# Hybrid GLA and RWKV-7 block with experts: waiting for pieces of a weight remainder, row loads on another queue, dummy products, gate tiles at the end of the last round

## The chip, the core and the metric

The kernel runs on one core of a Trainium2 chip. The metric is device time in microseconds of one execution. Engines: TensorE (PE in the rows, PEld for its weight loads), VectorE (DVE), ScalarE (ACT), GpSimd (POOL), SyncE (SP). TensorE's clock has two levels here, 1.2 and 2.4 GHz; the profile gives the granted clock of a stretch as a share of the higher one.

## What is computed

One decoder layer on 256 tokens of width 1024, in float32. With h = RMSNorm(x):

```
z = h @ w_in                                  # q, k, v, low rank, og | r, k, v, lora of RWKV | two gates
y_a = GLA(q, k, v, decay) normalised, * silu(og)
y_b = RWKV7(r, w, k, v, a, b) normalised, + bonus, * g
x = x + (sig(g_a) * (y_a @ w_branch_a) + sig(g_b) * (y_b @ w_branch_b)) @ w_out
x = x + MoE(RMSNorm(x))                       # 32 experts, top 4, clamped SwiGLU
out = RMSNorm(x)
```

Both mixers are causal recurrences over chunks of 64 tokens.

## The kernel before, in words

The mixers run in four rounds (`ITERS = 4`), each with one GLA head and four RWKV heads; then come the branch products (`ba`, `bb`), the output product, the router and the experts, two weight matrices each, streamed from memory.

**Weight blocks.** A block is 1024 x 256 of `w_in` (the order is `weight_blocks`, L71): per round rk, rr, rv, qk, gv, og, and after all rounds' blocks the gate blocks ga and gb of rounds 0 to 3, then wa, wb, wo. "rk2" below is the rk block of round 2. SP loads them in this order into a ring of three slots, each as soon as the last tile of the block three back is finished (L546 to L564). For all blocks but the gates a product of float32 precision is made of three faster ones: ScalarE rounds the block to `w_hi` (`split_hi`, L750, two buffers, so block n waits for the last tile of n - 2), POOL computes the remainder `w_lo` in four passes of two of the eight k slices each (`split_lo`, L688 to L697), and VectorE does so, in one operation, for rk0 and rv0 (`VECTOR_SPLITS`, L65 and L1357). The product is w_hi with hT_hi, w_hi with hT_lo, w_lo with hT_hi for each k (`project`, L1610). A tile is half a block (j = 0, 1), eight k steps; ahead of a tile's first step TensorE waits for the whole remainder of its block (`await_lo`, L474). Gate tiles are plain float32 products with `hT`, the sum of hT_hi and hT_lo, which POOL and VectorE make (`join`, L481) once og3's tiles are done.

**What sets the order.** Every engine runs its instructions in the order written; semaphores join them. Within a round TensorE's path is a recurrence with short products and answers from VectorE and ScalarE: transposes (tr), L, LL, X, levels i2 to i32 of a triangular inverse, Q and PT, then states (S), updates (U), GLA states and output (gS, go), norms, and the output y. Between these points TensorE does steps of the *next* round's tiles: `STEPS` (L59) says how many at each of the `POINTS`, `pieces` (L81) cuts the list of 52 tiles accordingly, and in the last round the point y takes all that is left (28 steps). ScalarE takes a finished tile out of PSUM at the same point (`take`) and splits the block two further on (L808).

**POOL's order** (L699 to L721) in round `it`: the remainders of gv and og of the next round, two eye copies for the next inverse (after the PT products), the remainders of rk, rr, rv two rounds on, `gla_end` (after the GLA rstd has come back through TensorE and ScalarE), the remainder of qk two rounds on, `rwkv_end` (after y_back of the next round), `bonus`.

**The end of a round.** y is filled; then the steps of point y; then y_sums (head sums of y squared), ScalarE's root, VectorE's reciprocal, `y_back` (L1690; in the next round's L stage, or for the last round at once), ScalarE's copy, POOL's `rwkv_end` which makes yB. TensorE waits for yA and yB before the first branch tile (L1967).

**The start.** SP loads x, then twelve small row loads, then the weights (L515 to L564). ScalarE squares x, takes the root, scales half of x (L768; VectorE the other half), splits blocks 0 and 1, and drains hT. VectorE, when hT_lo is done, builds the masks (L1335 to L1354), mixes the lora inputs, and makes rk0's remainder.

**The GLA norm** of a round: `gla_sums` on TensorE after state(2), ScalarE's `gla_root` after softplus, VectorE's reciprocal after five of the operations of `second_half`, TensorE's `gla_back` after update(3).

```python
def await_lo(eng, n):
    if blocks[n] in VECTOR_SPLITS:
        eng.wait_ge(w_lo_by_vector, VECTOR_SPLITS.index(blocks[n]) + 1)
    else:
        eng.wait_ge(w_lo_ready, KD // 2 * sum(b not in VECTOR_SPLITS for b in blocks[:n + 1]))
```

Of the kernel before, what the change touches and what calls it, by code (L numbers as in the profile page):

```python
# [16 lines left out]
P = 128  # L17
# [4 lines left out]
ITERS = 4  # L22
# [35 lines left out]
POINTS = ("prep", "tr", "L", "LL", "X", "i2", "i4", "i8", "i16", "i32", "pt", "s0", "u1", "s1", "u2", "s2", "u3", "y")  # L58
STEPS = (  # L59
# [8 lines left out]
LAST_BANKS = (6, 1)  # L68

# [11 lines left out]
def pieces():  # L81
# [4 lines left out]
    for it in range(ITERS):  # L86
        for point, count in zip(POINTS, STEPS[it]):
            if (it, point) == (ITERS - 1, POINTS[-1]):
                count = len(tiles) * KD - at
# [13 lines left out]
def fill_order():  # L103
# [26 lines left out]
    for it in range(ITERS):  # L130
# [40 lines left out]
        order.extend([("U", it, 2, 0), ("U", it, 2, 1)])  # L171
        more("u2")
        order.append(("S", it, 2))
        z(("ns", it))
# [8 lines left out]
        z(("vs", it))  # L183
    z(("vb", ITERS - 1))
    for m in range(KD):
        z(("ba", m))
        z(("bb", m))
# [23 lines left out]
def bass_hybrid_gla_rwkv7_moe_block(  # L211
# [8 lines left out]
    with ExitStack() as ctx:  # L220
# [293 lines left out]
        def _(sp):  # L514
            sp.dma_start(xs[:, :, :], x[0].rearrange("(a p) d -> p a d", p=P)).then_inc(x_in, 16)  # L515
            rows = [
                (R_MIXG, 8, norm_mix_g[0]), (R_W0, 8, rwkv_w0[0]), (R_A0, 8, rwkv_a0[0]), (R_KK, 8, rwkv_k_k[0]),
                (R_KA, 8, rwkv_k_a[0]), (R_RK, 8, rwkv_r_k[0].rearrange("h n -> (h n)")), (R_LNW, 8, rwkv_ln_w[0]),
                (R_LNB, 8, rwkv_ln_b[0]), (R_MU, 26, rwkv_mu[0]), (R_GB, 4, gla_gate_bias[0]), (R_NG, 2, gla_norm_g[0]),
                (R_FFN, 8, norm_ffn_g[0]),  # L520
            ]
            for r0, n, src in rows:
                sp.dma_start(prow[r0:r0 + n, :], src.rearrange("(r c) -> r c", c=P)).then_inc(rows_in, 16)
# [104 lines left out]
        def _(pool):  # L628
# [77 lines left out]
            for it in range(ITERS):  # L706
                split_lo("gv", it + 1)
                split_lo("og", it + 1)
                if it + 1 < ITERS:
                    inverses_start(it + 1)  # L710
                split_lo("rk", it + 2)
                split_lo("rr", it + 2)
                if it + 2 == ITERS:
                    join(pool, 0)
# [44 lines left out]

# [282 lines left out]
        def _(dve):  # L1042
# [209 lines left out]
            def round_(it):  # L1252
# [47 lines left out]
                if n:  # L1300
                    key_rstds(n)
# [938 lines left out]
```

## Time and profile before

| | us |
|---|---|
| median of 3 runs | 1493.51 (1490.66 to 1494.28) |
| the profiled execution, its own time | 1492.24 |
| its span, first to last instruction | 1489.9 |
| mean granted clock of TensorE in it | 0.977 |

"Busy" is the time in which an engine had an instruction in flight. A bracket behind an instruction gives the time that its engine sat idle just before it and what released it.

### The profile page before, as it was taken

How to read it: one execution, taken by the hardware profiler on the slowest of the kernel's cores; microseconds unless marked ns; L12 is line 12 of the kernel's file. 1: busy time of each engine (PE TensorE's matmuls, PEld its weight loads, DVE VectorE, ACT ScalarE, POOL GpSimd, SP SyncE). 2: the span in 40 equal slices, each digit the busy share in tenths (PEclk: the TensorE clock that was granted, in tenths of full speed). 3: DMA queues.
4: the chain of work that ended last, by engine and by line, in shares of the span. 5: the costliest groups of instructions: out<-in, count | busy, mean ns of one | idle time of the engine just before them, and what ended most of it. 6: DMA issues, size and time to landing. Idle time of an engine off the chain costs nothing.

```text
span 1489.9 us, 23264 instructions
## 1 busy us (share of the span) xinstructions
PE 1338.8 (90%) x9559; PEld 742.3 (50%) x9559; DVE 484.6 (33%) x987; ACT 315.2 (21%) x571; POOL 187.4 (13%) x169
## 2 busy tenths in 40 slices
PE   4989999989979999999899988988999899889986
PEld 4978788877868863333333323323333233323332
DVE  5646565654301132232222222221222122213222
ACT  4553546545120031011010001000100010001001
POOL 2663554712020000000000000000000000000000
PEclk8999999999989999999999999999999999999998
DMA  5431212211236979999999999999999999999993
GB/s 174 142 114 59 86 59 86 87 58 58 72 128 244 331 287 411 389 427 426 426 423 427 426 425 423 427 426 423 424 426 427 424 425 427 426 423 425 426 426 144
DMA packets 92277, 457.65 MB, mean 307 GB/s; under 512 B 7451, under 2 KB 57731, under 8 KB 59411
## 3 DMA queue, kind: packets, MB, share of 16 engines
q1 hardware_dynamic: 92179, 456.19, 76.0%
q8 instruction: 81, 1.33, 0.4%
q14 instruction: 17, 0.14, 0.0%
HBM read 455.12 MB, written 1.05 MB: 306 GB/s over the span
## 4 chain that ended last, share of the span: by engine, by line
PE 48%; DMA 39%; DVE 7%; issue 2%; ACT 2%; POOL 1%; SPq 0%; DVEq 0%; PEldq 0%
DMA w1s<-in_expert_w_dram 39%; PE pair L2094 15%; PE bank L1634 7%; PE bank L2139 4%; PE pair L1634 4%; PE bank L1975 2%; PE pair L1975 2%; PE pair L1770 1%; PE bank L1770 1%; PE bank L2012 1%; PE pair L2012 1%; PE bank L2057 1%; POOL w_lo L696 1%; DVE u L1103 1%; PE bank L2090 1%
## 5 line engine op out<-in xcount | busy, mean ns | idle before, releaser
L2094 PE MATMUL pair<-w1s,xg 128*64 128x512 f32 x2048 | 483.3, 607 | 72.1 <-DMA w1s<-in_expert_w_dram 62.1
L2094 PEld LDWEIGHTS pair<-w1s,xg 128*64 128x64 f32 x2048 | 141.1, 137 | 351.7 <-issue 252.5
L2139 PE MATMUL bank<-w2s,actT 128*64 128x512 f32 x1024 | 227.0, 595 | 0.0
L2139 PEld LDWEIGHTS bank<-w2s,actT 128*64 128x64 f32 x1024 | 70.7, 137 | 139.9 <-issue 139.9
L696 POOL TENSOR_TENSOR w_lo<-wring,w_hi 128x512 fp32r<-128x512 f32 (+1 forms) x96 | 126.2, 1348 | 90.3 <-ACT w_hi L758 90.3
L1492 DVE TENSOR_SCALAR ehot<-headones,same 128x128 fp32r<-128x128 f32 x33 | 9.4, 286 | 391.8 <-PE pair L2094 391.8
L1538 DVE TENSOR_TENSOR xs<-xs,pair 128x512 f32<-128x512 f32 x124 | 79.4, 681 | 114.5 <-PE pair L2181 114.5
L1005 ACT ACTIVATE work<-work 128x512 f32<-128x512 f32 x32 | 20.2, 632 | 452.0 <-DVE work L1513 452.0
L1503 DVE SCALAR_TENSOR_TENSOR eo_lo<-bank,slot_gate,eo_hi 128x512 fp32r<-128x512 f32 x32 | 24.0, 750 | 192.4 <-ACT eo_hi L1014 192.4
L1014 ACT ACTIVATE eo_hi<-bank,slot_gate 128x512 fp32r<-128x512 f32 x32 | 22.0, 688 | 288.3 <-PE bank L2139 288.3
L1634 PE MATMUL bank<-hT_hi,w_hi 128*128 128x256 f32 x184 | 59.2, 322 | 16.2 <-POOL w_lo L696 11.7
L1634 PE MATMUL bank<-hT_hi,w_lo 128*128 128x256 f32 x184 | 55.3, 301 | 0.0
L1634 PE MATMUL bank<-hT_lo,w_hi 128*128 128x256 f32 x184 | 54.9, 299 | 0.0
L2057 PE MATMUL bank<-sel,h_hi 128*128 128x256 f32 x140 | 39.3, 311 | 12.6 <-PE pair L2094 11.9
L2057 PEld LDWEIGHTS bank<-sel,h_hi 128*128 128x128 f32 x140 | 28.3, 202 | 41.1 <-issue 40.2
L1634 PEld LDWEIGHTS bank<-hT_hi,w_hi 128*128 128x128 f32 x184 | 38.5, 209 | 20.5 <-issue 14.7
L758 ACT ACTIVATE w_hi<-wring 128x2048 fp32r<-128x2048 f32 (+1 forms) x26 | 47.9, 1845 | 3.6 <-DMA wring<-in_w_in_dram 3.6
L1634 PE MATMUL pair<-hT_hi,w_hi 128*128 128x256 f32 (+1 forms) x160 | 46.7, 292 | 1.3 <-POOL w_lo L696 1.3
L1634 PE MATMUL pair<-hT_hi,w_lo 128*128 128x256 f32 (+1 forms) x160 | 45.2, 283 | 0.0
L1634 PE MATMUL pair<-hT_lo,w_hi 128*128 128x256 f32 (+1 forms) x160 | 44.7, 279 | 0.0
L1634 PEld LDWEIGHTS bank<-hT_lo,w_hi 128*128 128x128 f32 x184 | 38.7, 210 | 0.5 <-issue 0.5
L1634 PEld LDWEIGHTS bank<-hT_hi,w_lo 128*128 128x128 f32 x184 | 38.3, 208 | 0.0
(443 smaller groups left out, 1830.3 us busy)
## 6 DMA issues: line engine op xcount, KB each, us to landing
w1s<-in_expert_w_dram SPq DMA_DIRECT2D x128, 2048.0 KB, 24.4
w2s<-in_expert_w_dram SPq DMA_DIRECT2D x124, 1024.0 KB, 23.1
wring<-in_w_in_dram SPq DMA_DIRECT2D x29, 1024.0 KB, 5.3
wring<-in_w_in_dram SPq DMA_DIRECT2D x8, 512.0 KB, 4.7
wring<-in_w_branch_a_dram SPq DMA_DIRECT2D x4, 1024.0 KB, 6.4
wring<-in_w_branch_b_dram SPq DMA_DIRECT2D x4, 1024.0 KB, 5.3
wring<-in_w_out_dram SPq DMA_DIRECT2D x4, 1024.0 KB, 7.8
w2s<-in_expert_w_dram SPq DMA_DIRECT2D x2, 2048.0 KB, 21.1
```

The lines of the kernel that those rows point to most:

```text
L696: pool.tensor_tensor(lo[:, k:k + 2, :], slot[:, k:k + 2, :], hi[:, k:k + 2, :].bitcast(F32), ALU.subtract).then_inc(w_lo_ready, 1)
L758: act.activation(hi, slot, ACT.Copy).then_inc(w_hi_ready, 1)
L1014: act.activation(eo_hi[:, :], banks[5][:, :], ACT.Copy, scale=slot_gate[:, 0:1]).then_inc(eo_hi_ready, 1)
L1503: dve.scalar_tensor_tensor(out=eo_lo[:, :], in0=banks[5][:, :], scalar=slot_gate[:, 0:1], in1=eo_hi[:, :].bitcast(F32), op0=ALU.mult, op1= ...
L1538: return dve.tensor_tensor(acc[:, n, 512 * h:512 * h + 512], acc[:, n, 512 * h:512 * h + 512], banks[bank + h][:, :], ALU.add)
L1634: last = pe.matmul(o, w[:, k, cols], h[:, k, :], start=first, stop=end_)
L1770: last = pe.matmul(view(name, 4, CH)[tok[h], i - 4 * hh, :], mats[left][tok[h], i, :], mats[right][tok[h], i, :], start=True, stop=True)
L1975: last = pe.matmul(view(name, T), w[:, k, P * (m % 2):P * (m % 2) + P], src[:, k, :], start=(k == 0), stop=(k == KD - 1))
L2012: last = pe.matmul(view(name, T), gates[:, k, P * tt:P * tt + P], w[:, k, :], start=(k == 0), stop=(k == KD - 1))
L2057: last = pe.matmul(o[:, k, :], h[:, tt, f0:2 * P * part + 2 * P:2], sel[:, tt, :, :].rearrange("p e s -> p (e s)"), start=(tt == 0 and h i ...
L2094: last = pe.matmul(banks[1 + j // 2][64 * (j % 2):64 * (j % 2) + 64, :], x[:, k, :], w1s[:, k, 512 * j:512 * j + 512], start=False, stop=( ...
L2139: last = pe.matmul(banks[5][64 * dh:64 * dh + 64, :], actT[:, 2 * q + b, 64 * half:64 * half + 64], w2[:, f, 512 * dh:512 * dh + 512], sta ...
```

## The change

- `STEPS`: round 0 starts with 57 steps instead of 48; round 2 has 0, 6, 8 at s0, u1, s1 instead of 9, 0, 0; the last round has fewer at most points, 6 at y, and two new points: vs behind y_sums (6), vb behind y_back (16). The sums are 150, 93, 83, 90 (before 141, 93, 78, 104).
- A tile waits for its block's `w_hi` alone; the j = 0 tile waits for piece k // 2 of the remainder ahead of the third product of each even k. VectorE's remainders are cut in four.
- The twelve row loads go to ScalarE's queue, behind a preload of the root's table and ahead of its first wait. VectorE scales both halves of x.
- TensorE does 10, 6 and 4 dummy 128x128 products into bank 3: ahead of the rows' transpose, ahead of hT's, and behind it.
- `gla_sums` and the reciprocal come ahead of u2 and of `second_half`; ScalarE's `gla_root` ahead of u2's tiles and softplus.
- The joins come earlier: VectorE's ahead of the GLA states, POOL's ahead of splits that are empty in that round. Two of VectorE's GLA products come ahead of the levels, then one per level instead of two.
- The last round's branch products wait for yA ahead of the first ba tile and for yB ahead of the first bb tile.

```diff
 STEPS = (
-    (48, 4, 4, 4, 2, 5, 5, 5, 5, 5, 6, 8, 8, 8, 8, 6, 6, 4),
-    (0, 4, 4, 4, 2, 5, 5, 5, 5, 5, 6, 8, 8, 8, 8, 6, 6, 4),
-    (0, 4, 4, 4, 2, 5, 5, 5, 5, 5, 6, 9, 0, 0, 8, 6, 6, 4),
-    (0, 4, 4, 4, 2, 4, 4, 4, 4, 4, 6, 6, 6, 6, 6, 6, 6, 4),
+    (57, 4, 4, 4, 2, 5, 5, 5, 5, 5, 6, 8, 8, 8, 8, 6, 6, 4, 0, 0),
+    (0, 4, 4, 4, 2, 5, 5, 5, 5, 5, 6, 8, 8, 8, 8, 6, 6, 4, 0, 0),
+    (0, 4, 4, 4, 2, 5, 5, 5, 5, 5, 6, 0, 6, 8, 8, 6, 6, 4, 0, 0),
+    (0, 3, 3, 3, 2, 4, 4, 4, 4, 4, 4, 4, 4, 5, 5, 4, 5, 6, 6, 16),
 )
...
-        def await_lo(eng, n):
+        def await_lo(eng, n, k):
             if blocks[n] in VECTOR_SPLITS:
-                eng.wait_ge(w_lo_by_vector, VECTOR_SPLITS.index(blocks[n]) + 1)
+                eng.wait_ge(w_lo_by_vector, KD // 2 * VECTOR_SPLITS.index(blocks[n]) + k // 2 + 1)
             else:
-                eng.wait_ge(w_lo_ready, KD // 2 * sum(b not in VECTOR_SPLITS for b in blocks[:n + 1]))
+                eng.wait_ge(w_lo_ready, KD // 2 * sum(b not in VECTOR_SPLITS for b in blocks[:n]) + k // 2 + 1)
...
-            for r0, n, src in rows:
-                sp.dma_start(prow[r0:r0 + n, :], src.rearrange("(r c) -> r c", c=P)).then_inc(rows_in, 16)
...
+            act.preload_act_table(ACT.Sqrt)
+            for r0, n, src in rows:
+                act.dma_start(prow[r0:r0 + n, :], src.rearrange("(r c) -> r c", c=P)).then_inc(rows_in, 16)
             act.wait_ge(x_in, 16)
...
-            act.wait_ge(rstd_ready, 1)
-            act.activation(xn[:, 0, :], xs[:, 0, :], ACT.Copy, scale=stat[:, 4:5]).then_inc(xn_ready, 1)
             split_hi(0)
...
                 more("s1")
+                gla_root(it)
                 more("u2")
                 if n:
                     softplus(n)
-                gla_root(it)
...
-            dve.tensor_scalar(xn[:, 1, :], xs[:, 1, :], stat[:, 5:6], None, ALU.mult).then_inc(xn_ready, 1)
+            for tt in range(NT):
+                dve.tensor_scalar(xn[:, tt, :], xs[:, tt, :], stat[:, 4 + tt:5 + tt], None, ALU.mult).then_inc(xn_ready, 1)
...
                 if n:
                     key_rstds(n)
+                if it + 2 == ITERS:
+                    join(dve, 1)
                 gla_state(it, 0)
...
                 update(it, 2)
+                await_drained(dve, ("ns", it))
+                dve.reciprocal(roots[:, 16:18], roots[:, 16:18]).then_inc(gla_rstd, 1)
                 halves_of = second_half(n) if n else iter(())
...
+            def keep_warm(n):
+                for _ in range(n):
+                    pe.matmul(banks[3][:, 0:P], ident[:, :], ident[:, :], start=True, stop=True)
...
                 if k0 == 0:
                     begin(name)
                     if n < split_blocks:
-                        await_lo(pe, n)
+                        pe.wait_ge(w_hi_ready, n + 1)
...
+                        if m == 2 and j == 0 and k % 2 == 0:
+                            await_lo(pe, n, k)
...
                 update(2)
+                gla_sums(it)
                 more("u2")
                 state(2)
-                gla_sums(it)
...
                 more("y")
                 y_sums(it)
+                more("vs")
...
             y_back(ITERS - 1)
-            pe.wait_ge(yA_ready, ITERS)
-            pe.wait_ge(yB_ready, ITERS)
+            for tile, first, stop in PIECES[ITERS - 1, "vb"]:
+                project(*tile, first, stop)
             for m in range(KD):
-                for key, kind, src in (("ba", "wa", yA), ("bb", "wb", yB)):
+                for key, kind, src, done in (("ba", "wa", yA, yA_ready), ("bb", "wb", yB, yB_ready)):
+                    if m == 0:
+                        pe.wait_ge(done, ITERS)
```

With the new steps these blocks begin here: rk2 at the first step of pt in round 0, rv2 at the third of u2, qk2 at the fifth of u3; gv2 at the third of LL in round 1, rk3 at the fourth of pt, qk3 at the second of y; gv3 at the second of X in round 2; ga0 at the first of u1 in round 2; gb3 at the first of vb.

## Rows read from the trace of the kernel before

**Rows 1.** Stretch of the experts: us, each engine's busy time, PEclk, DMA share, GB/s

```profile
692.00:1489.00 797.00, 705.22 (x3218) 251.55 (x3216) 193.90 (x415) 82.01 (x169) 0.00 (x0) 0.99 0.98 413
```

**Rows 2.** Chain that ended last, around the first branch products: start, us, what

```profile
436.13 6.10 issue
442.23 9.81 PE bank L1975 x32
452.04 6.91 PE pair L1975 x32
```

**Rows 3.** The same chain, from the start to round 0's first tiles

```profile
0.72 5.08 DMA xs<-in_x_dram
...
18.09 0.33 DVE before L1335
...
32.06 2.21 DVE w_lo L1361
...
34.32 7.48 PE bank L1634 x48
...
81.74 1.81 ACT w_hi L758
...
83.62 6.12 POOL w_lo L696 x4
...
89.88 8.69 PE bank L1634 x48
98.57 5.68 PE pair L1634 x48
```

**Rows 4.** Timeline of the start, ScalarE and VectorE: start, us, instruction

```profile
8.03 1.28 ACT L766 ACT_TABLE_LOAD   x1
...
9.92 1.15 ACT L768 ACTIVATE yA<-xs,stat 128x1024 f32<-128x1024 f32 x1 [0.31 <-DVE stat L1068]
9.92 0.75 DVE L1070 TENSOR_SCALAR yA<-xs,stat 128x1024 f32<-128x1024 f32 x1
```

**Rows 5.** Timeline of POOL, rounds 0 and 1

```profile
144.30 0.61 POOL L655 COPY mT<-eye 128x512 f32<-128x512 f32 x1 [18.52 <-PE pair L1804]
...
145.50 4.96 POOL L696 TENSOR_TENSOR w_lo<-wring,w_hi 128x512 fp32r<-128x512 f32 x4
...
179.82 1.33 POOL L662 TENSOR_TENSOR og<-og,gx 128x512 f32<-128x512 f32 x1 [2.98 <-ACT gx L840]
181.26 2.52 POOL L665 TENSOR_SCALAR yA<-og,pcol 128x256 f32<-128x256 f32 x2
...
196.01 1.28 POOL L681 TENSOR_TENSOR ys<-ys,ysd 128x512 f32<-128x512 f32 x1 [7.08 <-ACT ysd L850]
...
202.92 11.59 POOL L696 TENSOR_TENSOR w_lo<-wring,w_hi 128x512 fp32r<-128x512 f32 x8
```

**Rows 6.** Timeline of TensorE, instructions behind its longer idle times in the rounds

```profile
127.87 0.68 PE L1770 MATMUL bank<-mT,mN 64*64 64x64 f32 x16 [2.27 <-DVE mT L1283]
...
175.76 0.55 PE L1634 MATMUL bank<-hT_hi,w_hi 128*128 128x256 f32 x1 [3.36 <-POOL w_lo L696]
...
208.47 0.36 PE L1632 MATMUL bank<-w_hi,hT_hi 128*128 128x256 f32 x1 [2.19 <-POOL w_lo L696]
...
329.13 0.69 PE L1819 MATMUL pair<-Ss,PTs 64*64 64x64 f32 x8 [2.62 <-DVE Ss L1216]
330.66 5.83 PE L1634 MATMUL bank<-hT,wring 128*128 128x256 f32 x16 [0.83 <-issue]
...
435.04 1.09 PE L1674 MATMUL pair<-ident,roots 128*64 128x128 f32 x16 [1.57 <-DVE roots L1332]
```

**Rows 7.** TensorE's waits up to 545 us: us in total, times, longest

```profile
PE pair L1948 <- DVE roots L1322: 2.5, 2, 1.5
```

**Rows 8.** Timeline of ScalarE, round 0, the root for the GLA norm

```profile
172.28 1.28 ACT L835 ACT_TABLE_LOAD   x1
173.58 0.26 ACT L835 ACTIVATE roots<-bank,epsc 128x2 f32<-128x2 f32 x1
```

More of the change, by code:

```diff
@@ L183, in fill_order @@
         z(("vs", it))
+        more("vs")
     z(("vb", ITERS - 1))
+    more("vb")
     for m in range(KD):
@@ L710, in _ @@
                     inverses_start(it + 1)
+                if it + 2 == ITERS:
+                    join(pool, 0)
                 split_lo("rk", it + 2)
                 split_lo("rr", it + 2)
-                if it + 2 == ITERS:
-                    join(pool, 0)
                 split_lo("rv", it + 2)
@@ L758, in split_hi @@
                 act.activation(hi, slot, ACT.Copy).then_inc(w_hi_ready, 1)
+            rows = [
+                (R_MIXG, 8, norm_mix_g[0]), (R_W0, 8, rwkv_w0[0]), (R_A0, 8, rwkv_a0[0]), (R_KK, 8, rwkv_k_k[0]),
+                (R_KA, 8, rwkv_k_a[0]), (R_RK, 8, rwkv_r_k[0].rearrange("h n -> (h n)")), (R_LNW, 8, rwkv_ln_w[0]),
+                (R_LNB, 8, rwkv_ln_b[0]), (R_MU, 26, rwkv_mu[0]), (R_GB, 4, gla_gate_bias[0]), (R_NG, 2, gla_norm_g[0]),
+                (R_FFN, 8, norm_ffn_g[0]),
+            ]
+            act.preload_act_table(ACT.Sqrt)
+            for r0, n, src in rows:
+                act.dma_start(prow[r0:r0 + n, :], src.rearrange("(r c) -> r c", c=P)).then_inc(rows_in, 16)
             act.wait_ge(x_in, 16)
@@ L946, in round_ @@
                 y_root(it)
+                more("vs")
             for j in range(2):
@@ L968, in _ @@
             y_rstd_back(ITERS - 1)
+            for tile, _, stop in PIECES[ITERS - 1, "vb"]:
+                if stop == KD:
+                    take(*tile)
             def split_biases():
@@ L1275, in round_ @@
                 products, moved = gla_products(it), shift_steps(n) if n else iter(())
+                for _ in itertools.islice(products, 2):
+                    pass
                 for lev, nth in zip(LEVELS[1:], range(len(LEVELS))):
@@ L1287, in round_ @@
                             pass
-                        for _ in itertools.islice(products, 2):
+                        for _ in itertools.islice(products, 1):
                             pass
@@ L1309, in round_ @@
                 state(it, 1)
-                if it + 2 == ITERS:
-                    join(dve, 1)
                 if n:
@@ L1320, in round_ @@
                     pass
-                await_drained(dve, ("ns", it))
-                dve.reciprocal(roots[:, 16:18], roots[:, 16:18]).then_inc(gla_rstd, 1)
                 update(it, 3)
@@ L1360, in _ @@
                 hi, lo, slot = w_parts(n)
-                dve.tensor_tensor(lo, slot, hi.bitcast(F32), ALU.subtract).then_inc(w_lo_by_vector, 1)
+                for k in range(0, KD, 2):
+                    dve.tensor_tensor(lo[:, k:k + 2, :], slot[:, k:k + 2, :], hi[:, k:k + 2, :].bitcast(F32),
+                                      ALU.subtract).then_inc(w_lo_by_vector, 1)
             shift(0)
@@ L1894, in round_ @@
                 y_sums(it)
+                more("vs")
             def gla_scores(it):
```

19 lines of the change are left out of this document (8 added, 11 removed).

## Prediction, written before the changed kernel was seen

> **What bounds the kernel now.** I read the stretches first, then the chain that ended last, then TensorE's idle time before single instructions, then the engines that release it. The experts' stretch has its DMA at 98% [rows 1]; there only the start counts. Nearly all edits lie ahead of it, in the mixers (0 to 501 us). There TensorE works almost without a break; the chain is its own matmuls, with a 6.10 us hole before the branch products [rows 2]. So the mixers last as long as TensorE's work plus its holes plus the stretches at the lower clock (1.2 GHz; granted 2.4 otherwise). The price of that clock is in the rows: 48 products took 8.69 us right after a hole, 5.68 us the next time [rows 3]; 32 instructions 9.81 us after a hole of 6.10, then 6.91 [rows 2]. So a hole of 3 us or more costs some 2.9 us beyond itself. Expert loads are issued behind branch tiles of TensorE, so what the mixers gain should arrive at the end 1 to 1. No work disappears: 416 steps before and after. A split step is three products, 5.68 / 16 = 0.355 us [rows 3]; a gate step is 2 instructions, 6.91 / 16 = 0.432 us [rows 2].
>
> **The start.** The first remainder by VectorE ends at 34.27 and TensorE starts then [rows 3]. Ahead of it VectorE's chain runs without a pause from the constants at 18.09, behind x's landing (0.72 + 5.08), the squares and a table load of 1.28 us at 8.03 [rows 3, 4]. The change preloads that table (-1.28), scales both halves of x on VectorE (two of about 0.75 instead of ScalarE's 1.15 beside one [rows 4]), and issues the first weight load ahead of the twelve row loads. A second 1 MB load then runs beside x; no row shows that for x, so it can cost 0 to 5.08 us (another x); I take 1, since a load issued first should mostly be served first. With ScalarE's first split earlier too, I take 1.5 us for the constants. TensorE then waits for one quarter of 2.21 us, which saves 1.7. Start: -3.2. The dummies shorten the first tile if they raise the clock, but that tile ends long before VectorE's chain; they run in idle time and I cost them at nothing (all twenty in the path would be 20 x 2 x 0.2 = 8 us).
>
> **Round 0's first tiles.** rr of round 1 waits for its split (81.74) and four POOL passes (6.12), then takes 8.69 [rows 3]. Now two products go at once and the rest follow a quarter of 6.12, or 1.53 us, apart; after the last quarter 4 + 24 products remain, 28 x 0.118 = 3.3 us, where 48 took 8.69: -5.4, or -2.7 at the lower clock; I take -4.8. Nine more steps come here, 9 x 0.355 = +3.2. With the start: -3.2 - 4.8 + 3.2 = **-4.8** when the transposes begin.
>
> **Nine steps ahead: new waits.** Weight blocks now begin nine steps earlier in every round, and POOL's order is unchanged.
> - rk2 begins right behind the PT products. POOL copies two eyes and begins the remainder 1.2 us after them; passes of 4.96 / 4 = 1.24 [rows 5]. The first lands 2.6 us behind PT, the next at 3.9 and 5.1: six steps end at 5.8 instead of 2.1. **+3.7**.
> - rv2's wait of 3.36 [rows 6] and its slow clock (2.9) go, since its split comes earlier: **-6.3**.
> - qk2 begins four steps into u3, 2.8 us behind the GLA rstd's transposes. POOL first does two of gla_end's operations, which begin after ScalarE's copy; from that copy to the end of the first pass are 1.33 + 2.52 + 1.24 us [rows 5], and ScalarE is some 2.4 us behind the transposes. First piece at 7.5: **+4.5**.
> - gv2 begins two steps into LL of round 1, about 10.7 us behind y_sums. POOL's rwkv_end follows y_back in the L stage; from its start to the remainder's are 202.92 - 196.01 = 6.9 us [rows 5], first piece 16.4 us behind y_sums: **+5.7**. The old wait, 2.19 [rows 6], goes with what follows it: -4.3.
> - By the same rows: rk3 three steps into pt (reached 1.1 behind PT, pieces at 2.6 and 3.9) **+2.2**; qk3 in y (reached 5.9 behind the transposes, pieces at 7.5 and 8.7) **+2.3**; gv3 in X of round 2 (reached 13.0 behind y_sums, piece at 16.4) **+3.4**.
> Clock for these (2.9 after the long ones, about 1 after the short): +9.0, between 0 and 17.
>
> **Smaller edits.** VectorE's shifts held up TensorE by 2.27 [rows 6]; two of the scalings behind them move ahead of the loop and POOL's pass falls elsewhere: -2.0 in round 0, -1.0 in round 2. The sums for the GLA norm move ahead of u2, so the reciprocal no longer waits behind VectorE's second half; queued behind its new wait are that half and the states. Two waits go: -2.5 [rows 7]. VectorE's join stands ahead of the GLA states: 2.62 + 0.83 of waiting and 5.83 instead of 16 x 0.216 = 3.46 for the gate products [rows 6] go, **-5.9**; queued behind the join are the GLA states, which TensorE needs only after ranks and key_back. POOL's join moves past splits that are empty in that round: nothing.
>
> ScalarE's root now precedes softplus, so it loads tables twice more per round. The row: a load of 1.28 at 172.28, the next operation at 173.58, no pause [rows 8]. The copy that POOL waits for comes 2.6 later, which is in the 2.4 above. The Trainium skill (ScalarE: Activation LUTs, "What ACT_TABLE_LOAD costs") gives 1.28 us for the load and another 1.38 for a drain, 2.66 for every switch; by that, qk2's and qk3's first pieces would each come 2.8 us later, and the sum would be some 5 us worse.
>
> **The last round.** 14 gate steps leave it (14 x 0.432 = -6.05); round 2 does these in place of nine split steps (+6.05 - 3.2 = +2.85), whose +3.2 is counted in round 0: **-3.2**. Before, 28 steps stood ahead of y_sums, 12.1 us; then TensorE waited 1.57 [rows 6] and 6.10, and ran at the low clock for 2.9 more [rows 2]. Now 6 steps stand ahead, 6 cover the root, 16 cover POOL's rwkv_end (16 x 0.432 = 6.9 against 6.1), and ba's first tile (3.5) needs yA alone. All three go: **-10.6**. The cover is thick: even with ScalarE changing tables for gate tiles (two loads, 2.6 us), yB comes before ba's first tile ends. wb's first block loads after the 12th of these steps, over 8 us before it is used.
>
> **Sum.** -4.8 + 3.7 - 6.3 + 4.5 + 5.7 - 4.3 + 2.2 + 2.3 + 3.4 + 9.0 - 2.0 - 1.0 - 2.5 - 5.9 - 3.2 - 10.6 = -9.8. The profiled execution took 1492.24 us (span 1489.9), 1.3 below the median of 1493.51; by it 1482.4, by the median 1483.7. I say **1482**.
>
> **Rivals.**
> - *POOL's pieces come in time.* The six new waits (21.8) and their clock (9.0) do not appear: 1482 - 31 = 1451; with half of them 1466. For: each tile may begin on its split alone. Against: POOL's order and the rows of its passes. 8%.
> - *Little is left.* POOL's passes take 1.53 us beside VectorE instead of 1.24 [rows 3, 5], in six waits of about two pieces +3.5, and the clock costs its upper bound, +8: 1486 to 1494, mostly within 0.3% (4.5 us, about what a measurement of this kernel tells from no change). 18%.
> - *Table switches pause.* If each of the two added loads in rounds 0 and 1 held ScalarE for a second 1.28, POOL's copy would come 2.6 later in each: +5, 1487. Against: no pause in [rows 8]. 4%. The drain of the Trainium skill's section above is this rival.
> - *Slower.* POOL's in-order queue becomes the bound of rounds 0 to 2: each remainder begins behind eyes, gla_end or rwkv_end while TensorE stands on it in order, and the lateness runs on from tile to tile. Price: six waits with clock of 31 must exceed 31 + 9.8 + 4.5 = 45 us, 7.5 each instead of 5. Decided where a first piece lands over 8 us after TensorE's arrival. Then 1499. For: gv2 already shows 5.7. Against: between waits POOL has holes of 7 us [rows 5]. 5%.
> - *Hidden anyway.* The expert stream, at 98% [rows 1], would take what the mixers give. Against: its loads wait for branch tiles. 1493. 3%.
>
> **Numbers.** The forecast, 1474 to 1489, has 62%; the first rival in full or half 8, little left 18, table pauses 4, slower 5, hidden 3; a quarter of little left still lies under 1489. The range 1466 to 1492 leaves out the full first rival, the slower one and the tail of the third. Faster by over 0.3% 0.78, within 0.17, slower 0.05.
>
> **What would show it.** The 6.10 hole before the first branch product gone, and its tile at 0.216 per instruction; the hole before rk of round 0 shorter, rr's 4.54 gone; new holes before rk2, qk2, gv2, gv3, each released by POOL's remainder, with the clock falling behind them; y_sums of round 0 some 4 us earlier, and most of that lead gone after round 1. I am wrong if those holes are missing, if the branch products begin less than 5 us earlier, or if the experts do not move along.

## The result, and the profile after

The changed kernel takes 1488.30 us, the median of 12 runs (1483.67 to 1494.18); the kernel before, on the same chip, 1492.12 (12 runs, 1490.66 to 1494.95). The ratio is 0.997, 95% interval 0.9958 to 0.9981. A repeat on another chip gave 1487.32 against 1493.32, ratio 0.9958 (0.9945 to 0.9971). So the change gives 4 to 6 us, where 10 to 11 were forecast. The profiled execution took 1483.67 (span 1481.5). It is the fastest of the 12; that is the first thing to keep in mind when reading it.

The first transposes of rounds 0 to 3 and the first output product cut the mixers into stretches. The timeline of TensorE, changed kernel (start, us, instruction):

```profile
103.62 0.60 PE L1735 MATMUL pair<-ident,AR 128*128 128x128 f32 x4
...
188.71 0.64 PE L1735 MATMUL pair<-ident,AR 128*128 128x128 f32 x4
...
276.95 0.63 PE L1735 MATMUL pair<-ident,AR 128*128 128x128 f32 x4
...
358.18 0.63 PE L1735 MATMUL pair<-ident,AR 128*128 128x128 f32 x4
...
491.95 1.35 PE L2034 MATMUL bank<-wring,gates 128*128 128x256 f32 x5 [1.04 <-DVE gates L1389]
```

In the kernel before the same five stand at 104.10, 187.69, 268.71, 351.27 and 501.43. The mixers end 9.5 us earlier; the rest takes 989.6 us instead of 988.5, so only 1.1 us of the gain is lost in the experts. The profiled execution alone would have looked like a forecast come true.

The same view, the instructions behind the new waits, and then the end of the mixers in the chain that ended last (answers to [rows 2, 6]):

```profile
143.73 0.39 PE L1653 MATMUL pair<-hT_hi,w_lo 128*128 128x256 f32 x1 [2.24 <-POOL w_lo L689]
...
181.26 0.58 PE L1653 MATMUL bank<-hT_hi,w_lo 128*128 128x256 f32 x1 [4.06 <-POOL w_lo L689]
...
204.46 0.58 PE L1651 MATMUL bank<-w_lo,hT_hi 128*128 128x256 f32 x1 [5.61 <-POOL w_lo L689]
...
238.24 0.39 PE L1653 MATMUL bank<-hT_hi,w_lo 128*128 128x256 f32 x1 [1.18 <-POOL w_lo L689]
...
274.65 0.39 PE L1653 MATMUL pair<-hT_hi,w_lo 128*128 128x256 f32 x1 [1.20 <-POOL w_lo L689]
...
292.73 0.58 PE L1651 MATMUL pair<-w_lo,hT_hi 128*128 128x256 f32 x1 [3.32 <-POOL w_lo L689]
```

```profile
428.56 7.10 PE pair L1653 x32
435.66 6.91 PE bank L1997 x32
```

These are rk2, qk2, gv2, rk3, qk3 and gv3, in the places that the prediction named, 17.6 us in all, each released by a piece of POOL's remainder. (Between the later pieces of rk2, rk3 and qk3 TensorE stands for another 0.26 to 0.29 us at a time.) The gate steps now run straight into the branch products: no hole of 6.10, and 32 instructions take 6.91 at once, not 9.81.

The start looks different from the forecast. Timelines of TensorE, VectorE and POOL, changed kernel:

```profile
10.44 0.44 PE L1607 MATMUL bank<-ident,prow 104*128 104x104 f32 x1 [2.44 <-DMA prow<-in_norm_ffn_g_dram]
10.66 2.81 PE L1601 MATMUL bank<-ident 128*128 128x128 f32 x12
13.27 1.06 PE L1616 MATMUL bank<-ident,yA 128*128 128x128 f32 x4
...
33.37 3.57 DVE L1369 TENSOR_TENSOR w_lo<-wring,w_hi 128x512 fp32r<-128x512 f32 x4
44.76 2.50 DVE L1369 TENSOR_TENSOR w_lo<-wring,w_hi 128x512 fp32r<-128x512 f32 x4 [7.81 <-ACT w_hi L751]
...
34.55 6.01 POOL L689 TENSOR_TENSOR w_lo<-wring,w_hi 128x512 fp32r<-128x512 f32 x4 [16.16 <-ACT w_hi L751]
```

Three things show. The rows are transposed at 10.44, when their last load lands (7.98 before). Six dummies (12 instructions) then stand for 2.81 us ahead of hT's transposes. And VectorE's first four quarters take 3.57 us, partly beside POOL's pass; its second four, with POOL idle, take 2.50.

### The profile page after: what moved, and what is told of

Read it like the earlier page. It is cut to its first block, busy times and chain, and to the rows that moved or that the text cites. A ratio compares the mean times of both kernels' runs of the same rounds, so it can differ in the third digit from the quotient of the medians.

```text
span 1481.5 us, 23353 instructions
## 1 busy us (share of the span) xinstructions
PE 1344.1 (91%) x9599; PEld 747.9 (50%) x9599; DVE 479.2 (32%) x994; ACT 320.6 (22%) x575; POOL 183.7 (12%) x169
## 4 chain that ended last, share of the span: by engine, by line
PE 48%; DMA 41%; DVE 4%; POOL 2%; issue 2%; ACT 1%; ACTq 0%; SPq 0%; DVEq 0%; PEldq 0%; POOLq 0%
DMA w1s<-in_expert_w_dram 41%; PE pair L2116 14%; PE bank L1653 5%; PE pair L1653 4%; PE bank L2161 4%; PE pair L1997 2%; PE bank L1997 2%; PE pair L1789 2%; PE bank L1789 2%; PE bank L2034 1%; PE pair L2034 1%; PE bank L2079 1%; POOL w_lo L689 1%; PE pair L1651 1%; PE bank L2112 1%
## 5 line engine op out<-in xcount | busy, mean ns | idle before, releaser
L1009 ACT ACTIVATE work<-work 128x512 f32<-128x512 f32 x32 | 20.2, 632 | 452.8 <-DVE work L1522 452.8
L1653 PE MATMUL bank<-hT_hi,w_hi 128*128 128x256 f32 x176 | 54.1, 308 | 2.3 <-DVE hT_lo L1084 2.3
L1653 PE MATMUL pair<-hT_hi,w_lo 128*128 128x256 f32 (+1 forms) x168 | 48.3, 287 | 4.3 <-POOL w_lo L689 4.3
L1653 PE MATMUL bank<-hT_lo,w_hi 128*128 128x256 f32 x176 | 51.2, 291 | 0.0
L1653 PE MATMUL pair<-hT_hi,w_hi 128*128 128x256 f32 (+1 forms) x168 | 50.4, 300 | 0.0
L1653 PEld LDWEIGHTS bank<-hT_hi,w_hi 128*128 128x128 f32 x176 | 35.5, 202 | 4.3 <-issue 3.5
L2079 PE MATMUL bank<-sel,h_lo 128*128 128x256 f32 x140 | 36.2, 289 | 0.6 <-DVE h_lo L1434 0.6
```

Of the source, the lines that this page charges most:

```text
L1653: last = pe.matmul(o, w[:, k, cols], h[:, k, :], start=first, stop=end_)
L2079: last = pe.matmul(o[:, k, :], h[:, tt, f0:2 * P * part + 2 * P:2], sel[:, tt, :, :].rearrange("p e s -> p (e s)"), start=(tt == 0 and h i ...
```

## The experiments

Each is the changed kernel or the kernel before with one edit, timed beside the kernel before. In the expectations of "Where executions differ" and of "The end", "theory A" and "theory B" are two readings of one fact: the median stands 4.6 us above the profiled execution.

**Where executions differ.** The changed kernel again, unaltered.

> The changed kernel once more. In the execution shown the branch products end and the first out product begins at 491.95 (501.43 before) and the rest takes 989.55 (988.5 before); that execution is 4.6 us below the median of its kernel. Theory A, the mixers vary: in an execution near the median of 1488 the first out product begins at 495 to 498, with stretches at the lower clock or longer holes behind POOL's pieces that the shown execution does not have, and the rest stays at 989 to 990. Theory B, the experts vary or take it back: the first out product begins at 491 to 493 again and the rest takes 992 to 996. If this profiled execution is again at 1484 with 492 and 989.5, nothing is told apart but that the profiled executions are near the fast end.

Median 1487.32. Its profiled execution took 1500.5, the slowest of all, so that it shows what differs at its largest. Timeline of TensorE, the five marks and the wait ahead of rk2:

```profile
107.30 0.60 PE L1735 MATMUL pair<-ident,AR 128*128 128x128 f32 x4
...
147.41 0.39 PE L1653 MATMUL pair<-hT_hi,w_lo 128*128 128x256 f32 x1 [2.23 <-POOL w_lo L689]
...
198.70 0.63 PE L1735 MATMUL pair<-ident,AR 128*128 128x128 f32 x4
...
291.83 0.63 PE L1735 MATMUL pair<-ident,AR 128*128 128x128 f32 x4
...
373.68 0.63 PE L1735 MATMUL pair<-ident,AR 128*128 128x128 f32 x4
...
507.45 1.78 PE L2034 MATMUL bank<-wring,gates 128*128 128x256 f32 x7 [1.04 <-DVE gates L1389]
```

The first output product comes 15.5 us later than in the first execution, the rest takes 990.9: theory A, the mixers vary. Two stretches of 10 us behind rk2 (us, each engine's busy time, granted clock, DMA share, GB/s), first of the first execution, then of this one:

```profile
140.00:150.00 10.00, 7.23 (x109) 6.06 (x104) 2.05 (x6) 3.38 (x7) 8.78 (x9) 1.00 0.29 97
150.00:160.00 10.00, 9.87 (x81) 7.93 (x80) 3.27 (x9) 5.48 (x10) 2.30 (x2) 1.00 0.02 4
```

```profile
140.00:150.00 10.00, 7.03 (x126) 6.08 (x125) 3.28 (x7) 4.93 (x7) 5.09 (x6) 0.97 0.33 107
150.00:160.00 10.00, 10.00 (x48) 7.48 (x48) 1.34 (x4) 3.26 (x7) 5.96 (x5) 0.50 0.01 2
```

The wait was the same, 2.24 and 2.23. In one execution the granted clock stays at 1.00 (2.4 GHz); in the other it is 0.50 (1.2 GHz) for the next 10 us. From PT of round 0 to the GLA norm's sums that costs 6.0 us; behind rk3's wait (1.18 and 1.17) it happens again and costs 6.2. The start makes the rest, 3.7 at the transposes:

```profile
34.16 1.36 DVE L1097 SCALAR_TENSOR_TENSOR ul<-dsh,pcol,zl 128x256 f32<-128x256 f32 x1
35.45 5.70 DVE L1369 TENSOR_TENSOR w_lo<-wring,w_hi 128x512 fp32r<-128x512 f32 x4
...
33.96 6.03 POOL L689 TENSOR_TENSOR w_lo<-wring,w_hi 128x512 fp32r<-128x512 f32 x4 [15.71 <-ACT w_hi L751]
```

Here POOL began first, and three of VectorE's four quarters run beside it, at 1.67 to 1.68 us from one to the next instead of 0.62; the last, behind POOL's end at 39.99, takes 0.68.

**POOL's order.**

```diff
-                split_lo("gv", it + 1)
+                if it == 0:
+                    split_lo("gv", it + 1)
                 split_lo("og", it + 1)
+                split_lo("rk", it + 2)
                 if it + 1 < ITERS:
                     inverses_start(it + 1)
                 if it + 2 == ITERS:
                     join(pool, 0)
-                split_lo("rk", it + 2)
                 split_lo("rr", it + 2)
                 split_lo("rv", it + 2)
-                gla_end(it)
                 split_lo("qk", it + 2)
+                gla_end(it)
+                split_lo("gv", it + 2)
                 rwkv_end(it)
```

> The change with POOL's list reordered: rk's remainder of round it+2 ahead of the two eyes for the inverses, qk's ahead of the GLA norm's last two operations, gv's ahead of the RWKV norm's last operations; nothing else differs. Theory A and my prediction's step on new waits (POOL's pieces come late, 17.6 us of holes by the trace after, with the clock behind them): the holes of 2.24, 4.06, 5.61, 1.18, 1.20 and 3.32 us shrink to 5 us or less in all, the first out product begins at 472 to 480 and the time is 10 to 20 us below the changed kernel's, 1468 to 1478. What is moved back in POOL's list is late next: the eyes by 5 us, the norms' ends by 5 us each. Rival, the holes only move: TensorE waits the same time in other places (the inverses' first product, the norm's transposes), and the time is within 4 us of the changed kernel's. Rival, the experts hide it: the first out product comes earlier by 10 us or more and the time stays at 1485 to 1489.

1462.91 (1460.26 to 1463.43), ratio 0.9791 (0.9778 to 0.9804): 30 us below the kernel before and below all that the theory allowed. None of the six waits is left; between 104 us and the end of the mixers the clock is 1.00, and the runs lie within 3.2 us of each other. Against the changed kernel in the same comparison (1487.32) that is 24 us; 17.6 of them are the waits; the rest I put down to the clock behind them.

**rk alone.** Only the line of rk moved.

> The change with one line of POOL's list moved: rk's remainder of round it+2 ahead of the two eyes for the inverses; qk's and gv's stay where the change has them. Between the two executions of the changed kernel that were looked at, 15.5 us differ in the mixers: 3.7 at the start (VectorE's four quarters beside POOL's first pass, 3.57 against 5.70), 6.0 between rk2 and the GLA norm's sums and 6.2 between rk3 and those, both at the lower clock behind waits of the same length (2.24 and 1.18) after which the other execution kept its clock. Theory, the clock behind the short waits: with rk's waits gone both stretches stay at the full clock in every execution; the waits' own 3.9 us go and 0 to 12 of clock, so the median is 1477 to 1483 and the runs lie within 6 us of each other, but for the start. Rival, it only moves: TensorE comes to qk2 and gv2 sooner and waits longer there, within 2 us of the changed kernel's 1488. Rival, the clock falls there anyway: 1484, spread as wide as before.

1481.68 (1479.78 to 1485.87), ratio 0.9926 (0.9912 to 0.994): inside the theory's range. Gone are the waits of rk2 and rk3, and the stretch from the head sums to the GLA norm's takes 20.2 us in both rounds, the value of the better execution. The runs still spread by 6 us.

**The nine steps moved back.** In the list of steps 57 becomes 48 in round 0, and the 0 at s0 of round 2 becomes 9; first on the changed kernel, then on that with POOL's new order.

> The change with nine split steps moved back: 48 instead of 57 in round 0's preparation, 9 instead of 0 at s0 of round 2; every weight block is then begun nine steps later in rounds 0 to 2, as in the kernel before. My prediction puts +21.8 us of waits and +9.0 of clock on the nine steps, less 10.6 of old waits that they end (rv2's 3.36 with its clock, gv2's 2.19 with its clock): undone, the time is 10 to 20 us below the changed kernel's, 1468 to 1478, and the holes are those of the kernel before (3.36 at rv2, 2.19 ahead of gv2). Rival, the nine steps are about neutral since the change's own order needs them (a block that is begun later leaves less work to cover the vector engine's operations in round 2): within 4 us of the changed kernel's. Rival, hidden by the experts: mixers shorter by 10 us, time the same.

1478.85, ratio 0.9913 (0.9894 to 0.9931), 8.5 below the changed kernel in the same comparison, a little less than expected, with a wait that nobody had expected. Timelines of POOL, VectorE and TensorE:

```profile
167.70 5.44 POOL L689 TENSOR_TENSOR w_lo<-wring,w_hi 128x512 fp32r<-128x512 f32 x4 [8.51 <-ACT w_hi L751]
...
169.30 0.17 DVE L1323 RECIPROCAL roots<-roots 128x2 f32<-128x2 f32 x1 [3.88 <-ACT roots L835]
...
170.29 1.73 DVE L1173 SCALAR_TENSOR_TENSOR AR<-kk,cm 128x512 f32<-128x512 f32 x1
172.06 1.64 DVE L1174 TENSOR_TENSOR AR<-u,cc 128x512 f32<-128x512 f32 x1
173.73 1.64 DVE L1175 TENSOR_TENSOR aa<-kk,aa 128x512 f32<-128x512 f32 x1
175.40 0.60 DVE L1221 SCALAR_TENSOR_TENSOR Ss<-Ss,wend,bank 128x64 f32<-128x64 f32 x2
...
176.15 0.34 PE L1838 MATMUL bank<-Ss,PTs 64*64 64x64 f32 x1 [4.56 <-DVE Ss L1221]
```

VectorE stands 3.88 us on the moved root of the GLA norm, and then its second half runs beside POOL at 1.64 to 1.73 an operation. In the changed kernel the same three take:

```profile
170.12 0.69 DVE L1173 SCALAR_TENSOR_TENSOR AR<-kk,cm 128x512 f32<-128x512 f32 x1
170.85 0.69 DVE L1174 TENSOR_TENSOR AR<-u,cc 128x512 f32<-128x512 f32 x1
171.57 0.69 DVE L1175 TENSOR_TENSOR aa<-kk,aa 128x512 f32<-128x512 f32 x1
```

> The kernel with POOL's list reordered (1462.9) and the nine split steps moved back (48 in round 0's preparation, 9 at s0 of round 2). With nine steps back and the change's POOL order (the run before) two new holes of 4.56 us stood ahead of the state products of rounds 0 and 1: VectorE waits for the GLA norm's sums, then its second half runs at 1.64 us an operation beside POOL instead of 0.69. Theory, the nine steps cover VectorE's chain and POOL's order does not change that: the holes of 4.56 are there again and the time is 8 to 14 us above 1462.9, at 1471 to 1477. Rival, the nine steps only cover POOL's late pieces, which come in time now: within 2 us of 1462.9. My prediction held the nine steps for a net cost of 20 us with POOL's old order; with POOL in time it would give them -10.6 (the two old waits with their clock), 1473.

1483.49, ratio 0.9929 (0.9913 to 0.9944): 20 us slower than with the nine steps, more than all three values. Waits of 3.61 ahead of the state products in rounds 0 and 1, of 1.8 to 2.8 ahead of the inverses, each on VectorE, and the clock behind them. So the nine steps forward cost 8.5 us with POOL's old order and gain 20 with the new one. Which of VectorE's operations lose their cover, one by one, stays open.

**The pieces.** Every split tile waits for its whole remainder:

```diff
                     if n < split_blocks:
-                        pe.wait_ge(w_hi_ready, n + 1)
+                        await_lo(pe, n, KD - 2)
...
-                        if m == 2 and j == 0 and k % 2 == 0:
-                            await_lo(pe, n, k)
```

> The change with every split tile waiting for its whole remainder at its start, as in the kernel before; all else as changed. Theory, by the steps of the prediction: in rr of round 1 the gain of 5.4 goes; at the six new waits TensorE begins after the last piece, 3.7 us behind the first, and has some 22 products of 0.118 left instead of about 6, so each costs 1.9 more, 11 in all; the first tile by VectorE about 1; the holes are now 6 to 9 us long, so the clock falls behind all of them: 1 to 12 more. Time 1504 to 1518. Rival, the pieces matter little since the products only stand in front of the next tile's wait: 1488 to 1496.

1526.67, ratio 1.0227 (1.0211 to 1.0243). The theory's sign, above its range. The first three of the six waits:

```profile
156.96 0.55 PE L1651 MATMUL pair<-hT_hi,w_hi 128*128 128x256 f32 x1 [6.41 <-POOL w_lo L689]
...
199.00 0.55 PE L1651 MATMUL bank<-hT_hi,w_hi 128*128 128x256 f32 x1 [8.04 <-POOL w_lo L689]
...
226.31 0.55 PE L1649 MATMUL bank<-w_hi,hT_hi 128*128 128x256 f32 x1 [9.58 <-POOL w_lo L689]
```

Each of the six is 4.0 us longer, 24 together, and the first product behind each runs at 0.55, the lower clock. Waiting by piece is worth 38 us in this kernel.

**The end.** The kernel before with only the last round's gate steps (6, 6 and 16) and the wait for yA alone.

> The kernel before with one part of the change: 28 gate steps of the last round spread as 6 at y, 6 behind y_sums and 16 behind y_back, and the first branch tile waiting for yA alone. My prediction's step on the last round gives -10.6 us (1.57 and 6.10 of holes and 2.9 of the lower clock), all of it arriving at the end: 1480 to 1483. Theory A (the mixers' gain counts 1 to 1): the same, first out product at 491 and experts at 988 to 990. Theory B (the experts take back part of what the mixers gain): first out product at 491, experts at 992 to 995, time at 1484 to 1488.

1482.58, ratio 0.9923 (0.9911 to 0.9936): -10.7, where -10.6 was forecast. In the profiled execution (1486.1, the slowest of the five) the stretch from round 3's transposes to the first output product is 10.3 us shorter than before; that product stands at 492.96, and the rest takes 990.7 us. So the gain arrives at the end, but for some 2 us by which the rest differs from one execution to another. This part alone is faster than the whole change.

**The start, in three edits on the kernel with POOL's new order.** Row loads back on SP's queue behind x:

> The kernel with POOL's list reordered (1462.9), its twelve row loads back on SP's queue behind x, as in the kernel before. In the change the rows' transposes began at 10.4 to 11.6 instead of 7.98 and VectorE's first remainder of hT at 15.1 to 16.6 instead of 13.94, although x was scaled earlier (8.5 to 10.0 instead of 9.9 to 11.1). Theory, the row loads land later on ACT's queue: the rows' transposes are back at 8.0, hT_lo begins at 13.0 to 13.5, the first remainder of rk by VectorE starts 1.5 to 2.5 us earlier and the time falls by as much, 1460.5 to 1461.5. Rival, the pass by POOL beside VectorE sets the end of rk's remainder (POOL starts at 32.5 whatever the rows do): within 1 us of 1462.9. Rival, x or the first weight load lands later behind twelve small loads: no change or 1 us slower.

1459.32, ratio 0.9765 (0.975 to 0.978), 3.6 us less; hT_lo begins at 13.92 (15.13 in the kernel with POOL's new order alone). More than expected, as VectorE comes to its quarters earlier and meets less of POOL's pass (4.66 instead of 5.71). The edit moves the rows to the other queue and ahead of the first weight load at once, so it does not tell which of the two made them late. VectorE's first remainder ahead of the last three mask levels:

```diff
             for k in range(len(LEVELS)):
+                if k == 3:
+                    split_by_vector(*VECTOR_SPLITS[0])
```

> The kernel with POOL's list reordered (1462.9), VectorE's first remainder of rk (four quarters) moved ahead of the last three of its six mask levels and of the lora shift, so that it starts as ScalarE's split ends (27.7) or a little later and is through before POOL's pass begins at 32.5. Theory, the two engines' passes slow each other (1.43 us a quarter beside POOL, 0.62 alone): the quarters take 2.5 us in all, the wait ahead of rk's first remainder product shrinks from 7.29 to about 2, and the time falls by 4 to 5.5 us: 1457 to 1459. What is late next: the lora shift by 2.5 us, needed by the ranks, some 20 us later. Rival, the slow passes are VectorE's own (four short passes cost 5.7 wherever they stand): the quarters take 5 to 6 again and the gain is 2 us or less. Rival, lost behind it: rr's remainder by POOL or the roots are late next and the gain is gone when the transposes begin, 1462 to 1463.

1455.31, ratio 0.9738 (0.9723 to 0.9753). Timelines of VectorE and POOL:

```profile
30.47 2.50 DVE L1348 TENSOR_TENSOR w_lo<-wring,w_hi 128x512 fp32r<-128x512 f32 x4
...
35.97 1.40 DVE L1097 SCALAR_TENSOR_TENSOR ul<-dsh,pcol,zl 128x256 f32<-128x256 f32 x1
...
35.40 6.23 POOL L689 TENSOR_TENSOR w_lo<-wring,w_hi 128x512 fp32r<-128x512 f32 x4 [17.46 <-ACT w_hi L753]
```

The quarters are at 2.50, and now it is the lora shift that runs beside POOL (1.40 instead of 0.48), where nothing waits for it. The mixers end 4.3 us earlier in the profiles, as expected; the medians differ by 7.6. No dummies:

> The kernel with POOL's list reordered (1462.9) without the twenty dummy products. My prediction costed them at nothing, since the first tile ends before VectorE's chain. Theory: 1462 to 1464, the first remainder product of rk at the same time. Rival, the dummies raise the clock for the first tiles: without them the first tiles take twice as long and the time is 2 us or more above, 1465. Rival, they hold up the rows' transposes: 1 to 2 us faster without, 1461.

1457.29, ratio 0.9762 (0.9747 to 0.9777): my theory, that they cost nothing, is wrong by 5 us. The timelines of TensorE, VectorE and POOL:

```profile
11.03 0.41 PE L1609 MATMUL bank<-ident,prow 104*128 104x104 f32 x1 [11.03 <-DMA prow<-in_norm_ffn_g_dram]
11.23 1.06 PE L1618 MATMUL bank<-ident,yA 128*128 128x128 f32 x4
...
31.34 2.49 DVE L1371 TENSOR_TENSOR w_lo<-wring,w_hi 128x512 fp32r<-128x512 f32 x4
...
33.66 5.05 POOL L689 TENSOR_TENSOR w_lo<-wring,w_hi 128x512 fp32r<-128x512 f32 x4 [15.78 <-ACT w_hi L753]
```

hT's transposes follow the rows' at once, and VectorE is through, but for 0.2 us, before POOL starts.

**The GLA norm moved back**, on POOL's new order.

> The kernel with POOL's list reordered (1462.9), the sums for the GLA norm, their root and their reciprocal back behind the third state step as in the kernel before. My prediction put the move at -2.5 us, two waits of 1.00 and 1.50 ahead of the transposes. Theory, as predicted: those two waits are back and the time is 1464 to 1467. Rival, the move costs: VectorE stood behind the sums for 2.08 to 3.88 us ahead of its second half, which made the state products late by 3.6 to 4.6 in the kernels with nine steps fewer; without that VectorE is ahead everywhere and the time falls, 1458 to 1462. Rival, hidden: within 1 us.

1464.64, ratio 0.9804 (0.9789 to 0.9819), 1.7 us slower; the intervals overlap, so the size is not shown. In the trace a wait of 1.42 ahead of the norm's transposes is back in round 1, and one of 0.40 in round 0; the longer one of before, 1.50 in round 2 [rows 7], is not.

**The start in the changed kernel itself.** First without dummies, then with all three edits of the start.

> The change without its twenty dummy products. On the reordered kernel their loss gave 5.6 us: six of them stood for 1.9 to 2.8 us between the rows' transposes and hT's, and VectorE's quarters, earlier by that, were through (2.49 us) before POOL's pass slowed them (5.71). Theory, the same here, less what the changed kernel's late pieces take back: hT_lo begins 13.4 to 13.7, the transposes of round 0 begin 3 to 6 us earlier than in the median execution, and the time is 1482 to 1485 (median 1488 with them). Rival, the later waits take it all back (POOL's list does not move with the start): within 1.5 us of 1488. Rival, the clock: without dummies the waits fall so that the clock drops in more stretches, 1488 or above.

1488.53, ratio 0.9958 (0.9945 to 0.9971): the rivals, -6.0 against the kernel before, as in the repeat. In the profiled execution (1489.82) the transposes of round 0 begin at 100.77, 2.9 us earlier than in the first execution, and the lead is gone behind rk2 and rk3 (clock 0.60 in 140 to 150 us, 0.74 in 240 to 260).

> The change with its start mended three times: no dummies, row loads on SP's queue, VectorE's first remainder ahead of the last mask levels; POOL's order as in the change. Theory, the start explains the miss: my forecast of 1482 had -3.2 for the start and -4.8 for the sum when round 0's transposes begin; mended, the transposes begin at 97 to 98.5 (104.1 before), 1.5 to 2 us better than forecast, and the time is 1478 to 1483. Rival, the clock behind the short waits (6 us each where it falls) explains as much: it is still 1483 to 1488, with a spread of 6 us or more. Rival, POOL's late pieces take the lead back: its holes grow by 2 us or more each and the time is 1484 to 1488.

1484.03 (1479.45 to 1488.57), ratio 0.9937 (0.9917 to 0.9957), where the kernel before took 1494.5 on this chip: -10.5. The transposes begin at 98.88. The absolute time lies above the theory's range and in that of the clock's rival, whose spread of 6 us or more came too; as a difference to the kernel before it is the forecast's. The third rival did not come: the six blocks wait as long as in the changed kernel (2.23, 4.06, 5.61, 1.17, 1.20, 3.32).

**Both together**, POOL's order and the start:

> The kernel with POOL's list reordered (1462.9) with both edits at the start: the row loads back on SP's queue (1459.3 alone) and VectorE's first remainder of rk ahead of the last mask levels (1455.3 alone). Theory, the two are gains of different causes (rows that land late; two engines' passes side by side), but both act on the same first remainder: the early quarters wait for ScalarE's split (28.5 there, 26 to 28 with the rows on SP's queue), so part of it adds: 1452 to 1455. Rival, they add in full: 1451.7 or less. Rival, the quarters wait for ScalarE's split alone and the rows no longer matter: 1455 to 1456.

> The best so far (1454.5: POOL's list reordered, rows on SP's queue, VectorE's first remainder early) without the dummies. Theory, the dummies behind the rows' transposes now stand in idle time, since with the rows on SP's queue they run at 8.2 to 10.1, before x is scaled: within 1 us of 1454.5. Rival, the lower clock: without dummies the first tiles run at the lower clock longer and it is 1 to 3 us slower. Rival, they still cost: 1451.5 to 1453.5.

1454.48, ratio 0.9737 (0.9724 to 0.975), and without the dummies 1455.03, ratio 0.9738 (0.9725 to 0.9751): 38 to 39 us below the kernel before, 33 below the changed one. The edits at the start overlap (8 us together, where the medians give 3.6, 7.6 and 5.6 alone, 17 in sum), and with the rows on SP's queue the dummies stand in idle time.

## Why the prediction was right and wrong

Stretches against the kernel before, in us. The forecast's column has its terms without the 9.0 for the clock, the GLA norm's -2.5 shared over three rounds.

| Stretch | forecast | first execution | repeat | no dummies | start mended |
|---|---|---|---|---|---|
| start, to the transposes of round 0 | -4.8 | -0.5 | +3.2 | -3.3 | -5.2 |
| to round 1 | -0.9 | +1.5 | +7.8 | +4.8 | +2.1 |
| to round 2 | +5.1 | +7.2 | +12.1 | +11.4 | +9.0 |
| to round 3 | -1.5 | -1.3 | -0.7 | +0.3 | -1.2 |
| to the first output product | -16.7 | -16.4 | -16.4 | -15.1 | -16.4 |
| clock, in the three rows of the rounds | +9.0 | | | | |
| sum | -9.8 | -9.5 | +6.0 | -1.9 | -11.6 |

**The step that failed is the start**, "-3.2", with "they run in idle time and I cost them at nothing". It can be read at the transposes of the roots in round 0's preparation, behind TensorE's first tiles. Timelines of TensorE: the kernel before, the first execution of the changed kernel, the repeat:

```profile
77.50 1.09 PE L1674 MATMUL bank<-ident,roots 128*64 128x128 f32 x16 [1.69 <-DVE roots L1152]
```

```profile
78.62 1.98 PE L1693 MATMUL bank<-ident,roots 128*64 128x128 f32 x16 [3.65 <-DVE roots L1157]
```

```profile
82.36 1.97 PE L1693 MATMUL bank<-ident,roots 128*64 128x128 f32 x16 [3.65 <-DVE roots L1157]
```

They come 1.1 and 4.9 us later, not 3.2 earlier. From them to the transposes of round 0 it is 26.60 us before, then 25.00 and 24.94: the -1.6 that the prediction had there (-4.8 + 3.2). So the stretch misses its -4.8 by 4.3 and 8.0 us, and all of it lies ahead of the roots. The mechanism, a quarter instead of a whole remainder, was there; in the first execution it saved 1.6, where 1.7 was forecast. But the masks of VectorE, the "constants" of the prediction, begin at 19.58 (20.75 in the repeat), later than the 18.09 of before and not 1.5 earlier.

Three things that I had priced at 1 us or nothing did it: the rows are there 2.5 to 3.6 us later, and TensorE takes them first; six of the dummies stand behind the rows and ahead of hT, in the path and not in idle time, at 1.9 to 2.8 us; and POOL's pass meets VectorE's. I had let POOL's pieces slow down beside VectorE, in a rival, and not VectorE's beside POOL. On POOL's new order the edits against each of the three gained 3.6, 5.6 and 7.6 us alone.

The 1.5 for the constants was too much even without these. With the start mended the masks begin at 17.76, 0.3 earlier than before: ScalarE rounds the first two weight blocks ahead of hT, waits 2.30 us for the first to land, and so begins hT_hi at 12.65 (12.98 before). So the -5.2 of that run also rests on VectorE's remainder ahead of the last mask levels, an edit that the forecast did not have: the roots' transposes come at 73.92 there, and at 76.09 with only the dummies left out.

With the start mended the difference of the medians is -10.5. With only the dummies left out the start is -3.3, but the medians stay at -6.0, since the rounds take more. So the start is shown as a cause, and not as the only one.

**The clock was a bound and not a number.** 9.0 was taken between 0 and 17. Measured against the forecast's waits, the rounds hold 4.7 in the first execution, 16.5 in the repeat, 13.8 without dummies and 7.3 with the start mended. Behind the three long waits the clock fell in every execution looked at; behind the short ones it fell or not, for 0 to 6 us each where I had taken 1. Together with the start's 3.7 that makes the runs spread by 10.5 us, against 4.3 before. Why it falls in one execution and not in the other, after equal waits, no run here shows; and as no execution near the median of the changed kernel was profiled, how the 4.6 us between the first execution and the median divide into start and clock stays open.

That the first execution's -9.5 meets the forecast's -9.8 is luck: its start is 4.3 too late, and its clock costs 4.3 less than was taken.

**What held.** The tail: forecast -10.6, alone -10.7. The six new waits: in the places named, with the releaser named; 17.6 us against 21.8 forecast, the three long ones (4.06, 5.61, 3.32) within 0.5 of their terms, the short ones 1.0 to 1.5 below (0.8 to 0.9 with the pauses between their pieces). The stretch of round 2 with the join and the gate steps: -1.3 for -1.5. The GLA norm: -2.5 forecast; moved back it cost 1.7, not clear of noise. The experts follow the mixers: the rest takes 988 to 991 us in all profiled executions. The whole lies inside the range, but the gain is 4 to 6 us instead of 10. One of the signs named was missed: y_sums of round 0 stand at 187.90 and 197.89, not some 4 us ahead of the 186.87 of before.

**The rivals.** *Little is left* (1486 to 1494) is the one that happened in size, by half of its cause: the clock does reach its upper end in the repeat, but POOL's passes cost what I had taken, and the start, which it did not have, made the rest. *Hidden anyway* is excluded by the end alone. *Slower* did not come: no first piece landed 8 us behind TensorE's arrival; waiting for whole remainders is what would have made it (8.04 and 9.58, 1526.7). *POOL's pieces come in time* is a kernel of its own: 1462.9, where the rival said 1451, and 1454.5 with the start mended. *Table switches pause*: ScalarE's timeline of the changed kernel, at the moved root, has

```profile
168.20 1.28 ACT L835 ACT_TABLE_LOAD   x1
169.49 0.26 ACT L835 ACTIVATE roots<-bank,epsc 128x2 f32<-128x2 f32 x1
```

an operation right behind the load, no pause. The further 1.38 us for a drain in the Trainium skill (ScalarE: Activation LUTs, "What ACT_TABLE_LOAD costs") is not seen here; the measurement decides.

## What to carry to other kernels

Work that is put into "idle time" must be checked against what the engine does next: a filler behind one event and ahead of another is on the path if the second is. When tiles are moved forward, the order of the engine that prepares them has to move as well; the same nine steps cost 8.5 us with the preparer's old order and gained 20 with its new one. One profiled execution can be the best of its kernel: put its own time beside the other runs before believing that a sum has come out.

## What the hardware showed that was not expected

VectorE and POOL slowed each other where both read two operands from SBUF. A quarter pass of VectorE takes 0.62 us alone and 1.67 to 1.68 beside POOL, its 128x512 operations of the second half 0.69 and 1.64 to 1.73; a pass of POOL 1.24 alone [rows 5] and 1.40 to 1.71 beside VectorE. The Trainium skill (SBUF — State Buffer, "Who interferes with whom") says that a VectorE instruction with two inputs in SBUF contends with a GpSimd instruction that reads SBUF, and calls the shared port pair an exclusive lock. The rows agree in kind: side by side, a quarter and a pass both take about 1.7, close to the 1.86 that 0.62 and 1.24 make one behind the other.

The granted clock behind a wait of 1.2 to 2.2 us was 1.00 in one execution and 0.50 for 10 us in another, with the same instructions around it. The seven kernels with POOL's new order and the nine steps, in which those waits are gone, have runs within 2.2 to 4.8 us of each other; the changed kernel's twelve spread by 10.5.
